# Router stage: the order of ScalarE's evictions around the last tile's norm, and twelve constant matmuls behind the last logits

### What does this kernel compute?

```python
x = layer_norm(DN_ALPHA * x + memory_attention(x, mem_k[l], mem_v[l], w_mq[l], w_mo[l]), ln_g[l, 1], ln_b[l, 1])
# hier_moe(x, ...): the router, then 32 experts of 1024 -> 512 -> 1024
grp_logits = xt @ w_grp + b_grp                          # 4 groups, the best one is taken
e_logits = jnp.einsum('nd,gde->nge', xt, w_er) + b_er    # 8 experts per group, the best two are taken
...
for gi in range(N_GROUPS):
    hid = jax.nn.silu(einsum(xt, w_gate[gi])) * einsum(xt, w_up[gi])
    out = out + jnp.einsum('nef,efd->nd', hid * combine[:, gi, :, None], w_down[gi])
x = layer_norm(DN_ALPHA * x + out, ln_g[l, 2], ln_b[l, 2])
```

### Which lines change?

In each of the two layers ScalarE used to do the norm's part of all three tiles and then evict all six turned halves; now it does the norm's part of tiles 2 and 0, evicts their four halves, does the norm's part of tile 1, and evicts its two halves. Behind the last logits TensorE also runs twelve matmuls of two constant 128x128 float32 tiles into PSUM bank 6, which nobody reads. The rest is unchanged.

```diff
+    WARM = 12
...
             def moe(l):
                 for t in ORDER:
                     logits(l, t)
+                for _ in range(WARM):
+                    mm(ps[:, 6, 0:P], ones[:], upper[:], start=True, stop=True)
                 pe.wait_ge(S("assigned"), count_at("assigned", l, 1))
...
                 attention(l)
-                norm(2 + 3 * l)
-                empty_jobs(("xt", 2 + 3 * l))
+                by_tile = jobs["xt", 2 + 3 * l]
+                norm(2 + 3 * l, (0, 1))
+                empty_jobs(("xt", 2 + 3 * l), by_tile[:4])
+                norm(2 + 3 * l, (2,))
+                empty_jobs(("xt", 2 + 3 * l), by_tile[4:])
                 load_gb(3 + 3 * l)
                 moe(l)
```

### Where does the old version spend its time?

One profiled execution on the slowest core, in us unless ns is written; L12 is line 12 of the kernel. 1 busy time (PEld: TensorE's weight loads), 2 busy tenths in 40 slices (PEclk: granted clock), 3 DMA queues, 4 the chain that ended last, 5 costly groups with the idle time before them and its releaser, 6 DMA issues.

```text
span 1883.3 us, 21663 instructions
## 1 busy us (share of the span) xinstructions
PE 1482.2 (79%) x9042; PEld 783.4 (42%) x9042; DVE 413.3 (22%) x954; ACT 259.8 (14%) x502; POOL 116.0 (6%) x266
## 2 busy tenths in 40 slices
PE   8999998789765776667599998996988767666763
PEld 6675566445321222122375554574453222222220
DVE  1135234141101110111411342332321111011104
ACT  2222112110000000000122211122000000000001
POOL 5112100000000000000020111000000000000000
PEclk9999999777988989899799978997867899989997
DMA  8335645665999999999633435464739999999993
GB/s 285 135 116 169 185 179 180 243 248 212 409 409 410 410 409 410 409 410 409 248 113 111 137 119 186 143 236 152 317 143 409 409 409 410 410 410 409 410 410 142
DMA packets 167249, 535.17 MB, mean 284 GB/s; under 512 B 5582, under 2 KB 23054, under 8 KB 167184
## 3 DMA queue, kind: packets, MB, share of 16 engines
q1 hardware_dynamic: 163296, 522.08, 72.0%
q0 software_dynamic: 2160, 5.89, 1.1%
q10 hardware_dynamic: 1728, 6.29, 1.0%
HBM read 521.75 MB, written 12.49 MB: 284 GB/s over the span
## 4 chain that ended last, share of the span: by engine, by line
PE 49%; DMA 35%; SPq 8%; DVE 4%; ACT 3%; issue 1%; DVEq 0%; ACTq 0%; POOL 0%
PE ps L636 12%; DMA scr<-in_w_up 9%; SPq L438 8%; DMA MEMB<-in_w_gate 8%; DMA scr<-in_w_gate 7%; PE ps L691 6%; PE ps L670 6%; DMA W<-in_w_up 5%; PE ps L954 5%; PE ps L934 3%; DMA W<-in_w_down 3%; PE ps L651 2%; PE ps L784 2%; DMA W<-in_w_gate 1%; PE ps L803 1%
## 5 line engine op out<-in xcount | busy, mean ns | idle before, releaser
L954 PE MATMUL ps<-W,scr 128*32 128x512 f32 x1536 | 211.7, 685 | 126.5 <-DMA W<-in_w_gate 69.6
L636 PE MATMUL ps<-XT,W 128*128 128x288 f32 x896 | 227.9, 417 | 3.5 <-ACT XT L1044 2.2
L636 PEld LDWEIGHTS ps<-XT,W 128*128 128x128 f32 x896 | 174.2, 196 | 53.9 <-ACT XT L1044 3.0
L934 PE MATMUL ps<-scr,X 128*128 128x128 f32 (+1 forms) x864 | 177.4, 341 | 0.0
L1544 DVE TENSOR_TENSOR scr<-scr,ps 128x512 f32<-128x512 f32 x16 | 11.0, 688 | 750.4 <-PE ps L954 750.4
L954 PE MATMUL ps<-scr 128*32 128x512 f32 x768 | 99.0, 641 | 84.9 <-DMA scr<-in_w_gate 30.5
L954 PEld LDWEIGHTS ps<-W,scr 128*32 128x32 f32 x1536 | 46.5, 120 | 276.1 <-DMA W<-in_w_gate 104.9
L934 PEld LDWEIGHTS ps<-scr,X 128*128 128x128 f32 (+1 forms) x864 | 136.7, 214 | 51.4 <-issue 24.3
L954 PE MATMUL ps<-MEMB,scr 128*32 128x512 f32 x768 | 107.3, 702 | 30.0 <-DMA MEMB<-in_w_gate 30.0
L670 PE MATMUL ps<-W,MEMB 128*128 128x512 f32 x256 | 116.4, 609 | 0.8 <-ACT MEMB L1071 0.8
L954 PEld LDWEIGHTS ps<-scr 128*32 128x32 f32 x768 | 21.8, 113 | 161.3 <-DMA scr<-in_w_gate 46.3
(11 more groups left out here) (286 smaller groups left out, 1368.8 us busy)
## 6 DMA issues: line engine op xcount, KB each, us to landing
W<-in_w_gate SPq DMA_DIRECT2D x32, 2048.0 KB, 23.8
W<-in_w_up SPq DMA_DIRECT2D x32, 2048.0 KB, 23.7
W<-in_w_down SPq DMA_DIRECT2D x32, 2048.0 KB, 23.9
scr<-in_w_gate SPq DMA_DIRECT2D x16, 2048.0 KB, 23.7
MEMB<-in_w_up SPq DMA_DIRECT2D x16, 2048.0 KB, 23.8
scr<-in_w_down SPq DMA_DIRECT2D x16, 2048.0 KB, 23.7
MEMB<-in_w_gate SPq DMA_DIRECT2D x16, 2048.0 KB, 23.6
scr<-in_w_up SPq DMA_DIRECT2D x16, 2048.0 KB, 24.1
```

Source lines behind the costliest of these rows:

```text
L636: last = mm(bank[:, 0:NT], w[:, k, c * P:(c + 1) * P], XT[:, k, :], start=(k == 0), stop=(k == KC - 1))
L934: last = mm(ps[:, k // 4, (k % 4) * P:(k % 4 + 1) * P], pairs_of_x(t)[:, k // 2, :, k % 2], PG[0:ROWS[t], t, :, :].rearrange("p j c -> p ( ...
L954: last = mm(ps[j * CAP:(j + 1) * CAP, bank, :], x[:, k, j * CAP:(j + 1) * CAP], w[:, j, i, c * HALF:(c + 1) * HALF], start=(part % 4 == 0 ...
```

### How long did it take before?

| what | value |
|---|---|
| time, median of 3 executions | 1882.28 us (1882.21 to 1882.9) |
| the profiled execution's own time | 1885.03 us |
| its span in the profile | 1883.3 us |
| TensorE matmul busy | 1482.2 us, 79% |
| VectorE busy | 413.3 us, 22% |
| ScalarE busy | 259.8 us, 14% |
| mean DMA rate over the span | 284 GB/s |
| chain that ended last: by engine | PE 49%, DMA 35%, DMA issue (SPq) 8%, DVE 4%, ACT 3% |

### What did the forecast say?

The router, which nothing overlaps, delays a weight stream near 410 GB/s that runs to the layer's end. Starting from 1882.28 us, 2.9 us saved per layer, 5.8 in all, with constants free, gave 1876.4 us (1864 to 1879, 8 in 10).

### Faster or slower?

Run time stayed within half a per cent, down by 0.2%.

The changed kernel takes 1880.26 us (median of 20 executions, 1877.67 to 1882.43), the kernel before 1883.54 us in 20 executions of the same comparison (1880.57 to 1888.03): ratio 0.998, 95% interval 0.9974 to 0.9987, some 3.3 us faster. The forecast was 1876.4 us, 1864 to 1879. It started from the 1882.28 us of the first three executions.

What follows compares the result with a forecast made beforehand.

Steps and rivals of the forecast that it cites:

- the run from tile 2's eviction to the last logits: Router: some 13 us of eviction, turning and logits, starting near 401.4 instead of 404.35 us, worth 2.9 us per layer.
- The feared delay of the last tile's norm: Router: ScalarE reaches the last tile's norm perhaps 1 us late, hidden by tile 0's logits (3.63 us).
- Should reach the end of the layer whole: Ahead of the first expert unit: a microsecond saved starts the weight stream a microsecond earlier, kept whole in both layers.
- a lasting rise of the clock: Constant matmuls lift TensorE's clock for the gather: chance 0.2; in both layers the time would be near 1864 us.
- a quarter as many matmuls as the gather's: Ahead of the gather: twelve constants, then an idle stretch, unlikely to lift the clock where the gather stayed at 0.50.
- the 25 records taken for matmuls: First gather: 25 matmuls in 7.30 us at clock 0.50, so twelve constants take about 3.5 us within 5.19 idle.
- The forecast's way to a slower end: Behind the last logits: twelve constants at 0.86 us take 10.3, overrun the idle stretch by 5.1; 1886.7 us.
- The price of the gather's clock: First gather: 8.82 us at full clock against some 15 at 0.50, so 6 us per layer could be had.

Runs made afterwards that it cites:

- its repeat: The changed kernel as it stands, run once more for a second trace; 1879.55 us, ratio 0.998 to the kernel before.

### Why the prediction missed

**The main cause of the outcome.** The kernel is 3.3 us faster because the early evictions make the router shorter, and not by more because in the profiles nearly two thirds of that gain is given back where TensorE's clock falls to 0.50. The two router stages together are 8.8 us shorter, measured up to the first refill of a weight buffer; with the evictions alone they are 8.6 us shorter. Of the 8.8 us, 3.0 are lost from the last expert unit of each layer on, which runs at clock 0.50 in 3.33 and 3.49 us instead of 1.92 and 1.93 (1.41 and 1.60 us with what follows it), and 2.7 us between the layers, where the mixer has two dips of the clock that the trace of the kernel before does not have. With ten constant matmuls more ahead of the fourth, last unit of each down projection (eight in each layer), and nothing else changed, the layers' last units took 1.92 us, the dips went, and the kernel took 1872.4 us instead of 1880.26. In its trace 5.6 us of the gain are these losses; 2.4 more lie between the layers, where the stretch became shorter than in the kernel before.

**The evictions: the mechanism held, the size was too small.** The forecast was that the run from tile 2's eviction to the last logits keeps its 13 us and starts earlier, worth 2.9 us per layer. The evictions alone brought 4.3 us per layer up to the first refill. The run began 3.1 us earlier against VectorE's residual sum, and it was 1.5 us shorter too. With TensorE hardly pausing, the clock stayed at 1.00 until tile 0's logits were done (1.97 instead of 3.63 us). The feared delay of the last tile's norm did not come: ScalarE reached it 3.04 us behind VectorE's residual sum, where it had taken 2.88 (403.79 against a sum at 400.91). Tile 0's logits would not have hidden it, as was said: TensorE had done with them and waited 0.88 us for that norm.

**"Should reach the end of the layer whole": the step that failed.** The forecast took a microsecond saved ahead of the expert units as saved at the layer's end. The weight stream did move whole; from the first refill to the last unit it took 454.41 us after 454.38. But the layer does not end with the stream. It ends with a unit of TensorE behind it and the norm, and then comes a mixer; both were taken as fixed, and both changed with the clock. So two errors of opposite sign stand behind the total: 3.0 us more gained in the two routers than forecast, and 5.7 us given back that were priced at nothing.

Windows of the changed kernel show the clock at 1.00 from 888.0 to 892.8 us and at 0.50 from there, in the wait of 3.23 us ahead of the unit that starts at 893.30. The Trainium skill, page "TensorE: Matmul & The Clock Gate", section "HAM oscillation — how this bites in real kernels", tells of such a case: where the work on a tile is shorter than the wait for the next one's data, TensorE is throttled again and the next tile starts cold. This trace agrees for the last unit, but it doesn't happen at each such wait: the kernel before waited 3.20 us ahead of its last unit and ran it at 1.00.

**The constant matmuls: right for the total, wrong on the way.** The forecast said that they cost nothing, and that a lasting rise of the clock was unlikely (0.2). Alone they gave 1884.09 us against 1883.49 of the kernel before beside them, nothing that can be measured. But the argument, that a quarter as many matmuls as the gather's could not lift the clock, failed. They lifted it at about 414.9 us, and it fell again at 418.3, in the pauses of VectorE's chain, 0.6 us ahead of the gather. The Trainium skill, page "TensorE: Matmul & The Clock Gate", section "What's actually happening", says that the default state is throttled and activity releases the throttle. The rise in this trace agrees; the gather does not, as it kept TensorE busy for 15.05 us at 0.50.

Their price was off too. The profile keeps two records of each of these float32 matmuls (twelve stand as x24, the gather's 24 as x48), so the 25 records taken for matmuls were half as many, and twelve are half of a gather, not a quarter. At the gather's pace (7.30 us for 25 records) their 24 records would have taken 7.0 us, an estimate that overruns the pause of 5.19 us. They took 4.74 us where 3.5 was said: at the same clock one of their records took 0.20 us (19 in 3.80 us) where the gather's took 0.29, and the last ones ran at 1.00. That they still fitted into the pause was luck. The forecast's way to a slower end, 0.86 us for one constant matmul, stands in no trace; one took 0.40.

**The price of the gather's clock was right.** It was put at 6 us per layer. With sixteen constant matmuls ahead of the ranks and six more ahead of the gather this took 8.71 us instead of 15.05, each router was 6.0 us shorter, and the kernel took 1862.64 us, 17.6 below the whole change. Of these 12.0 are the two router stages; the rest is mainly that the last units and the stretch between the layers had their old lengths again.

**The base.** The forecast started from 1882.28 us; over 20 executions the kernel before takes 1883.54. The forecast gain of 5.8 us taken from there gives 1877.7; so 1.3 of the 3.9 us between forecast and measurement are the base, and 2.5 the gain (3.3 us instead of 5.8).

**What stays open.** Why the last unit falls into the low clock in the changed kernel, in its repeat, with the evictions alone and with the constants alone, but not in the trace before and not with TensorE kept busy up to the gather, was not isolated. The stream's length is the same in all of them to 0.2 us, and the wait ahead of the unit is 3.20 us in the kernel before and 3.23 us in the changed one. The kernel before has its low stretch too, 11 us earlier in the same pass, on units behind which TensorE waits for weights anyway; so what differs is where the low stretches lie, and why they lie there is not shown. With the constants alone the mixer has the dips as well (mean clock 0.79 from 966 to 974 us and from 1038 to 1046), yet the stretch between the layers took 433.41 us there, against 433.77 in the kernel before: what they cost was won back behind them. Constants ahead of the two layers' last units alone, without those ahead of the other fourteen, were not tried, nor were the sixteen constants ahead of the ranks and the six ahead of the gather apart.

Each trace is one execution, and of the kernel before there is one, with a mean granted clock of 0.90. Over 53 executions of it this mean lay between 0.84 and 0.91, so they cannot all have had the same low stretches (in 30 of the whole change it lay between 0.876 and 0.897). The split into 8.8 us gained and 5.7 given back is that of these traces.

### What carries over to other kernels?

A saving ahead of a stream that bounds a stage moves the stream, but the end of the stage belongs to the engine behind it: compare the last unit's duration and granted clock in both traces before a loss is put down to the change itself. TensorE waits between its pieces of work here, and a shift upstream came with the same unit at 1.92 or at 3.33 us. Constant matmuls paid here where they reached without a pause to the work that they were to speed up, or fitted inside the wait that they filled: twelve that ended ahead of the gather gave nothing, and twenty-two that reached it gave 17.6 us more. Ten in the wait of 3.2 us ahead of each down projection's last unit gave 7.9 us, and thirty, which outgrew their waits, lost in the stream what they won behind it.

### What did the runs show of the hardware?

- The gather kept TensorE busy for 15.05 us without lifting the clock from 0.50. Behind constant matmuls that left no pause it began at 1.00 and kept it (8.71 us). With the constants alone, behind pauses of 1.1 and 0.9 us, it also began at 1.00, but the clock fell to 0.50 some 2 us later with TensorE busy, and it took 13.75 us. So a busy TensorE neither raised the clock in each case nor kept it.
- Constant 128x128 float32 matmuls, right behind the last logits, lifted the clock where gathers with 128x128 moving tiles, a third of them over only 32 rows, did not.
- The losses repeat in traces of separate executions of one kernel: last units of 3.33 and 3.49 us in one, 3.32 and 3.38 in the other, and 436.45 and 436.44 us between the layers. Yet the executions of the changed kernel spread over 4.8 us (1877.67 to 1882.43).
